# Gate and up of an expert fetched by one transfer into neighbouring rooms of the weight ring

### Which function is being tuned?

```python
grp = argmax(h @ w_grp + b_grp)                      # 4 groups of 8 experts
p_in, top_i = top_k(softmax(in_grp), 2)              # two experts of 32 for each token
...
def expert_block(args):
    x_blk, e = args
    return (silu(x_blk @ w_gate[e]) * (x_blk @ w_up[e])) @ w_down[e]
...
y = segment_sum(yb * slot_w[:, None], slot_tok, num_segments=T + 1)[:T]
```

### What was edited?

Gate and up of an expert are laid side by side in one tensor of 32 x 128 x 8192. In passes 3 to 12 one transfer fetches both, with 128 rows of 32 KB, into two neighbouring rooms; the rooms of the ring are put in another order so that these pairs are neighbours in memory. TensorE's wait for gate is then the wait for the joint transfer, and so is its wait for up. A joint transfer is issued when both rooms are free. The other passes fetch as before, in strips of the joint tensor. SyncE's loop over the passes is written out; TensorE's loop covers passes 3 to 12 (before: 1 to 10); the gain row of the final norm is made in pass 2 (before: pass 11).

```diff
-        slots = [sb(f"slot{s}", [P, SLOT]) for s in range(NSLOT)]
-        XH = sb("XH", [P, 2 * NT * D])
+        SLOTS = sb("SLOTS", [P, NSLOT * SLOT])
+        slots = [SLOTS[:, k * SLOT:(k + 1) * SLOT] for k in (0, 1, 2, 3, 5, 4)]
+        RING_AT = 17472
+        AR = sb("AR", [P, RING_AT + 2 * SLOT])
+        XH = AR[:, RING_AT + SLOT:RING_AT + 2 * SLOT]
...
-        RING = (AR[:, 6144:6144 + SLOT], AR[:, 6144 + SLOT:6144 + 2 * SLOT], slots[0][:, :], slots[1][:, :], slots[2][:, :],
-                slots[3][:, :], slots[5][:, :], slots[4][:, :], AR[:, RING_AT:RING_AT + SLOT], XH[:, :])
+        RING = (XH[:, :], AR[:, 6144:6144 + SLOT], AR[:, 6144 + SLOT:6144 + 2 * SLOT], slots[0][:, :], slots[1][:, :],
+                slots[2][:, :], slots[3][:, :], slots[5][:, :], slots[4][:, :], AR[:, RING_AT:RING_AT + SLOT])
+        WIDE = {9: AR[:, RING_AT:RING_AT + 2 * SLOT], 1: AR[:, 6144:6144 + 2 * SLOT], 3: SLOTS[:, 0:2 * SLOT],
+                5: SLOTS[:, 2 * SLOT:4 * SLOT], 7: SLOTS[:, 4 * SLOT:6 * SLOT]}
...
-        ROWS_PASS = NM - 4
+        ROWS_PASS = 2
+        WIDE_FROM, WIDE_TO = 3, NM - 2
+        is_wide = lambda m: WIDE_FROM <= m < WIDE_TO
...
+        def unit_of(m, kind, k):
+
+            if m == 0:
+                return QUAD * kind + k
+            return UP * m + UP + (2 * k + kind if is_wide(m) and kind < 2 else 2 * kind + k)
+
+        def freed_by(u):
+
+            before = u - NR - (u < APART + NR + 1)
+            if before < 3 * QUAD:
+                return before // QUAD, 0
+            m = before // UP - 1
+            kind = before % UP // 2
+            return (max(kind, 1) if is_wide(m) else kind), m
...
+                    if is_wide(m) and kind == 1:
+                        LOADS[m, 1, k] = LOADS[m, 0, k]
...
+            def pass_units(m, experts, kinds=(0, 1, 2), done=()):
+
+                for kind in kinds:
+                    for k in range(2):
+                        u = unit_of(m, kind, k)
+                        if u in done or (kind == 1 and is_wide(m)):
+                            continue
+                        if kind == 0 and is_wide(m):
+                            wait_freed(u, u + 1)
+                            sp.dma_start(WIDE[ring_of(u)], gate_and_up(experts[k])).then_inc(ring_loaded[ring_of(u)], 16)
+                        else:
+                            wait_freed(u)
+                            ring(u, experts[k])
...
-            with sp.Fori(0, rounds) as g:
-                for i in range(3, PERIOD + 3):
-                    pass_units(i, g)
+            for m in range(2, NM - 2):
+                pass_units(m, pass_experts(m))
...
-            with pe.Fori(0, rounds) as g:
-                for i in range(1, PERIOD + 1):
+            pair(0, 1)
+            pair_in(0, ROWS_PASS)
+            for n in range(2):
+                rows_from(FGC, 6 + n, n)
+            pair_turn(0, ROWS_PASS)
+            pe.wait_ge(sems["gain_taken"], 2)
+            pair_out(0, ROWS_PASS)
+            with pe.Fori(0, (WIDE_TO - WIDE_FROM) // PERIOD) as g:
+                for i in range(WIDE_FROM, WIDE_FROM + PERIOD):
                     pair(g, i)
...
+    laid["moe_w_gate_up_2"] = np.concatenate([gate, up], axis=2)
```

More of the change, by code:

```diff
@@ L156, in build @@
         SM_PIECE, SM_KEY = 16, 16 + 512
-        YT_AT, RING_AT = 17900, 17472
-        AR = sb("AR", [P, RING_AT + SLOT])
+        YT_AT = 17900
         YT = AR[:, YT_AT:YT_AT + KC * T].rearrange("p (a b) -> p a b", b=T)
@@ L270, in build @@
         NU = 3 * NE
-        ROWS_PASS = NM - 4
+        ROWS_PASS = 2
+        WIDE_FROM, WIDE_TO = 3, NM - 2
+        is_wide = lambda m: WIDE_FROM <= m < WIDE_TO
         FIRST_PARTS = ((0, 2), (2, 4), (4, 6), (6, KC))
         REFILLED = tuple(range(APART + 1, APART + QUAD))
+        PARTS_OF_UNIT = {7: 4, 8: 4, 9: 2, **{u: len(FIRST_PARTS) for u in REFILLED}}
         FIRST_BANKS = ((0, 1), (2, 3), (4, 5, 6, 7))
@@ L316, in build, with note_load @@
         PIECES = (SM[:, SM_PIECE:SM_PIECE + 512], AR[:, PIECE_AT:PIECE_AT + 512])
+        LOADS = {}
+        loads_of = [0] * NR
+        def note_load(m, kind, k, n):
+            r = ring_of(unit_of(m, kind, k))
+            loads_of[r] += n
+            LOADS[m, kind, k] = (r, loads_of[r])
+        for m in range(NM - 1):
+            for kind in range(3):
+                for k in range(QUAD if m == 0 else 2):
+                    u = unit_of(m, kind, k)
+                    if (m, kind) == (0, 0) and k == 0 or u == APART or (m == NM - 2 and kind):
+                        continue
+                    if is_wide(m) and kind == 1:
+                        LOADS[m, 1, k] = LOADS[m, 0, k]
+                    else:
+                        note_load(m, kind, k, PARTS_OF_UNIT.get(u, 1))
+        LOADS_IN_ROUND = {}
+        for m in range(WIDE_FROM, WIDE_TO - PERIOD):
+            for kind, k in ((0, 0), (0, 1), (2, 0), (2, 1)):
+                (r, n), (r_next, n_next) = LOADS[m, kind, k], LOADS[m + PERIOD, kind, k]
+                assert r == r_next and LOADS_IN_ROUND.setdefault(r, n_next - n) == n_next - n
         def sorted_from(at, n):
@@ L644, in _, with gate_and_up @@
             fill(3, sb_in[3])
-            kinds = [a[f"moe_w_{w}_2"] for w in ("gate", "up", "down")]
             released = ("gate_filled", "up_filled", "down_filled")
+            def gate_and_up(e):
+                return a["moe_w_gate_up_2"][bass.ds(e, 1)].rearrange("e p n -> p (e n)")
             def matrix(kind, e):
-                return kinds[kind][bass.ds(e, 1)].rearrange("e p n -> p (e n)")
+                if kind < 2:
+                    return gate_and_up(e)[:, kind * SLOT:(kind + 1) * SLOT]
+                return a["moe_w_down_2"][bass.ds(e, 1)].rearrange("e p n -> p (e n)")
             def kind_of(u):
                 return u // QUAD if u < 3 * QUAD else u % UP // 2
-            def pass_of(u):
-                return 0 if u < 3 * QUAD else u // UP - 1
             def ring(u, e):
@@ L676, in _ @@
             sp.wait_ge(sems["mod_filled"], 1)
-            ring(NR, NR % QUAD)
             ring(1, 1)
+            ring(2, 2)
             sp.wait_ge(sems["gate_columns"], 1)
@@ L686, in _ @@
                 sp.wait_ge(sems["qk_filled"], n)
-                ring(2 + u, (2 + u) % QUAD)
+                ring(3 + u, (3 + u) % QUAD)
             def ring_part(u, e, c0, c1):
@@ L695, in _ @@
             sp.dma_start(FIRST_ROOM, matrix(0, 0)).then_inc(sems["first_loaded"], 16)
-            ring_part(8, 0, ROOM_KEPT, SLOT)
+            ring_part(9, 1, ROOM_KEPT, SLOT)
             early_piece(1)
@@ L703, in _, with wait_freed, pass_experts @@
                         sp.wait_ge(sems["filled"], order[r] + 1)
-                    ring_part(6 + u, (6 + u) % QUAD, q * SLOT // 4, (q + 1) * SLOT // 4)
-            ring_part(8, 0, 0, ROOM_KEPT)
+                    ring_part(7 + u, (7 + u) % QUAD, q * SLOT // 4, (q + 1) * SLOT // 4)
+            ring_part(9, 1, 0, ROOM_KEPT)
             sp.wait_ge(sems["x_in_sums"], 1)
             sp.wait_ge(sems["xn_ready"], 2 * NT + 1)
[L708 to L726, removed]
+            ring(10, 2)
+            def wait_freed(*units):
+                for kind, m in sorted({freed_by(u) for u in units}):
+                    sp.wait_ge(sems[released[kind]], m + 1)
+            def pass_experts(m):
+                return [sp.value_load(WHICH[0:1, 2 * m + 2 + k:2 * m + 3 + k], min_val=0, max_val=NE - 1) for k in range(2)]
+            def pass_units(m, experts, kinds=(0, 1, 2), done=()):
+                for kind in kinds:
+                    for k in range(2):
+                        u = unit_of(m, kind, k)
+                        if u in done or (kind == 1 and is_wide(m)):
+                            continue
+                        if kind == 0 and is_wide(m):
+                            wait_freed(u, u + 1)
+                            sp.dma_start(WIDE[ring_of(u)], gate_and_up(experts[k])).then_inc(ring_loaded[ring_of(u)], 16)
+                        else:
+                            wait_freed(u)
+                            ring(u, experts[k])
             sp.wait_ge(sems["place_ready"], 1)
@@ L733, in _ @@
                     ring_part(u, experts[u % 2], c0 * EFF, c1 * EFF)
-            pass_units(1, done=len(REFILLED), experts=experts)
-            pass_units(2)
-            rounds = (NM - 3) // PERIOD
-            with sp.Fori(0, rounds) as g:
-                for i in range(3, PERIOD + 3):
-                    pass_units(i, g)
+            pass_units(1, experts, done=REFILLED)
+            for m in range(2, NM - 2):
+                pass_units(m, pass_experts(m))
             def part_units(m, kind, experts):
[L742 to L745, removed]
+                units = [unit_of(m, kind, k) for k in range(2)]
+                wait_freed(*units)
                 w = SLOT // PARTS[m, kind]
@@ L754, in part_units @@
```

(47 more changed lines are left out.)

### What did one profiled run look like?

The page is one execution under the profiler, slowest core; times in us unless marked ns, Lnnn a source line. Parts: engine busy times, 40 slices in busy tenths (PEclk is TensorE's granted clock), DMA queues, the critical chain, the costliest instruction groups (busy, mean ns, idle before and its releaser), DMA issues.

```text
span 978.2 us, 15590 instructions
## 1 busy us (share of the span) xinstructions
PE 945.9 (97%) x6404; PEld 524.9 (54%) x6404; DVE 466.9 (48%) x865; ACT 201.1 (21%) x448; POOL 29.6 (3%) x89
## 2 busy tenths in 40 slices
PE   8999999999999999999999989999989898889997
PEld 7788977576666665468855433333323333333332
DVE  4466476196665668717643834533322212222214
ACT  3433445211111001315542101111101110101102
POOL 8200000000000000000000000000000000000000
PEclk9999999999999999999999999999989999999999
DMA  9434022684666689774059999999999999999995
GB/s 356 200 100 166 3 87 87 267 328 197 281 275 274 276 338 432 284 301 151 24 194 340 337 431 427 426 427 427 427 425 427 427 427 427 427 428 426 416 414 220
DMA packets 32259, 301.47 MB, mean 308 GB/s; under 512 B 6336, under 2 KB 6464, under 8 KB 14528
## 3 DMA queue, kind: packets, MB, share of 16 engines
q1 hardware_dynamic: 32048, 300.23, 74.9%
q10 hardware_dynamic: 144, 0.26, 0.1%
HBM read 299.43 MB, written 1.05 MB: 307 GB/s over the span
## 4 chain that ended last, share of the span: by engine, by line
PE 81%; DMA 10%; SPq 6%; issue 1%; DVE 1%; ACT 1%; ACTq 0%; DVEq 0%
PE PS L2155 13%; PE PS L1791 11%; PE PS L1384 10%; PE PS L1841 9%; DMA slot<-in_moe_w_up_dram 8%; PE PS L1389 8%; PE PS L2174 7%; SPq L754 6%; PE PS L2125 4%; PE PS L1617 2%; PE PS L1916 2%; PE PS L1738 2%; DMA slot<-in_moe_w_down_dram 2%; PE PS L2100 1%; PE PS L1835 1%
## 5 line engine op out<-in xcount | busy, mean ns | idle before, releaser
L1791 PE MATMUL PS<-XH,slot 128*128 128x256 f32 x512 | 113.0, 379 | 0.0
L1791 PEld LDWEIGHTS PS<-XH,slot 128*128 128x128 f32 x512 | 97.2, 190 | 19.1 <-issue 6.7
L1384 PE MATMUL PS<-XH,slot 128*128 128x256 f32 x432 | 97.3, 382 | 1.7 <-DMA slot<-in_w_in_dram 1.7
L2155 PE MATMUL PS<-slot,ATT 128*32 128x512 f32 x544 | 87.5, 609 | 2.9 <-DMA slot<-in_moe_w_gate_dram 2.9
L2174 PE MATMUL PS<-slot,ATT 128*32 128x512 f32 x576 | 82.4, 621 | 8.1 <-DMA slot<-in_moe_w_up_dram 5.4
L1384 PEld LDWEIGHTS PS<-XH,slot 128*128 128x128 f32 x432 | 80.7, 190 | 15.0 <-issue 2.7
L2155 PE MATMUL PS<-slot,MASKS 128*32 128x512 f32 x576 | 85.2, 594 | 0.5 <-ACT MASKS L1294 0.3
L2155 PE MATMUL PS<-AR,ATT 128*32 128x512 f32 x368 | 73.5, 601 | 6.2 <-issue 4.2
L2785 DVE SCALAR_TENSOR_TENSOR AR<-AR 128x384 f32<-128x384 f32 x112 | 59.9, 612 | 0.0
L2125 PE MATMUL PS<-AR,DIAG 128*128 128x512 f32 x120 | 57.6, 605 | 0.0
L2155 PE MATMUL PS<-AR,MASKS 128*32 128x512 f32 x288 | 56.5, 594 | 0.0
(11 more groups left out here) (510 smaller groups left out, 1286.8 us busy)
## 6 DMA issues: line engine op xcount, KB each, us to landing
slot<-in_moe_w_gate_dram SPq DMA_DIRECT2D x17, 2048.0 KB, 32.9
slot<-in_w_ffn_dram SPq DMA_DIRECT2D x16, 2048.0 KB, 8.4
slot<-in_moe_w_up_dram SPq DMA_DIRECT2D x15, 2048.0 KB, 27.2
slot<-in_moe_w_down_dram SPq DMA_DIRECT2D x15, 2048.0 KB, 32.6
AR<-in_ada_w_dram SPq DMA_DIRECT2D x16, 1536.0 KB, 14.3
AR<-in_moe_w_gate_dram SPq DMA_DIRECT2D x9, 2048.0 KB, 28.5
AR<-in_moe_w_down_dram SPq DMA_DIRECT2D x8, 2048.0 KB, 29.0
AR<-in_moe_w_up_dram SPq DMA_DIRECT2D x7, 2048.0 KB, 34.4
```

Source lines behind the costliest of these rows:

```text
L1384: ins = pe.matmul(dst, w[:, c * width + col:c * width + col + n], HT[:, c, :], start=(c == 0), stop=(c == KC - 1))
L1791: ins = pe.matmul(PS[:, b, (f % 2) * T:(f % 2 + 1) * T], slots[s][:, c * 512 + f * P:c * 512 + (f + 1) * P], HT[:, c, :], start=(opens and ...
L2155: ins = pe.matmul(PS[r0:r1, bank_, :], src[:, r0:r1], w[k][:, at:at + 512], start=start, stop=stop)
```

### What were the times without the change?

| what | us |
|---|---|
| time before, median of 3 runs (979.45 to 981.07) | 979.63 |
| the profiled execution's own time | 979.96 |
| its span in the profile | 978.2 |
| TensorE busy | 945.9 |
| VectorE busy | 466.9 |
| ScalarE busy | 201.1 |
| TensorE idle for DMA of up matrices at the product of line 2174, after 540 us | 8.1 and 3.4 |
| longest single one of these | 2.7 |
| longest idle time of TensorE after 600 us, at 711.76 us, released by nothing that the profile shows | 4.20 |

### What was expected?

Both DMA (29.5 us a pass) and TensorE (25.03 us) could set the end, their order in pass 12 deciding. Terms +6.9, -1.1, -1.4, -0.5, +1.5 gave +5.4, taken as +5.0: 984.6 us, 8 in 10 between 980.6 and 987.2.

### What happened to the run time?

Change in run time: +0.39%.

The changed kernel takes 984.54 us in the median (981.93 to 985.41), the kernel before, on the same chip, 980.20 us (979.45 to 981.33). The ratio is 1.0039, with a 95% interval of 1.0029 to 1.0049: slower by 4.3 us. The profiled execution was the fastest of the six, 981.93 us with a span of 980.2 us; the other five took 984.35 to 985.41 us, and a second profile further down is nearer to them.

What follows compares the result with a forecast made beforehand.

Steps and rivals of the forecast that it cites:

- The mechanism of the forecast: Pass 12: gate must wait for up's landing too; TensorE then has three passes in one piece, downs' landing no longer binds.
- the clock: After a wait of some us TensorE starts at half speed, 8.77 us product against 7.0: +1.5 us.
- reserve of loaded rooms: TensorE begins with loaded rooms, uses them up at about the ninth pass, then waits for DMA in each pass.
- gate of pass 12 behind the landing: Pass 12: gate, run before the last up lands at 897.34, afterwards stands behind that landing: +6.9 us.
- the landing comes earlier: Joint transfers' fewer, longer rows save some 0.05 us each, about 1 us over twenty; -1.1 us in the sum.
- idle times that close: TensorE's 1.40 us idle before the gate at 917.11 and other idle time vanish: -1.4 and -0.5 us.
- The way to the other side: Rate above 433 GB/s, last joint landing 5 us or more earlier, no clock lost: near 978 us; faster by over 0.2%: 0.08.
- the queue stayed fed: Transfers are issued some 30 us ahead of landing; rooms freed one product later cost only about 7 us of that.

### Why was the prediction right?

The forecast was a loss of about 5 us, 984.6 us; measured were 984.54 us and a loss of 4.3 us, and in a second set of runs 983.90 us and a loss of 3.6 us. Two executions of the changed kernel were profiled: the first took 981.93 us, the fastest of all, and the second 984.73 us. The mechanism of the forecast held. Its sum left out one small term and took a chance event, the clock, for certain.

**The main cause of the loss** is the joint wait of pass 12, the last pass fetched by joint transfers: its gate product, 6.9 us long, can no longer run while its up matrices arrive, and nothing behind it waits long enough to make that good. That was the step the forecast rested on, and it is shown three ways. With the joint transfers of passes 7 and 12 alone made separate, and eight passes still fetched jointly, the kernel took 979.09 us (ratio 0.9989). With the joint wait kept and the long rows taken away it took 985.45 us. With every joint transfer made separate and the rest of the change kept it took 980.17 us, the time of before. (Pass 12 alone wasn't tried, as TensorE's loop has one body for passes 7 and 12. That it is 12 and not 7 that costs is read from the traces: after the landing of pass 7 TensorE still waits for DMA in every pass up to 12, and after that of pass 12 no more.)

**Why the loss appears at the end only.** In the passes up to 12 a pass takes TensorE 25.0 us and DMA 29.5 us, so once its reserve of loaded rooms is used up TensorE waits in each pass, whichever product stands behind the wait: in passes 6 to 12 of the changed kernel 1.9 to 4.8 us each. From pass 12's gate on TensorE has three passes. In the first profile it takes 76.15 us for them (894.97 to 971.12), and some 72.6 us of these stand ahead of the last part of the last down, which takes 3.6. DMA has two downs and two whole passes (29.4 MB) left, which ended 68 us after the last up of pass 12 in the kernel before. Before, the first gate of the three passes was already done at that landing, so TensorE came to the last part of the last down 0.25 us before that had landed. Now all three gates stand behind the landing, 72.6 us against 68, and TensorE ends last.

**The sum, term by term**, for the second profile of the changed kernel (execution 984.73 us), whose last scatter starts at 973.93 us against 969.15 us before, so 4.8 us later:

| term | forecast, us | measured, us | from |
|---|---|---|---|
| gate of pass 12 behind the landing | +6.9 | +6.9 | 894.97 to 901.83 us in the first profile, at full clock |
| half-speed stretch after the wait | +1.5 | +1.7 | 8.77 against 7.07 us |
| the landing comes earlier | -1.1 | -1.3 | 896.08 against 897.34 us |
| idle times that close | -1.9 | -1.9 | 1.40, 0.25 and 0.25 us, none of them left |
| the end of a product, where an idle time closed | 0 | -0.6 | three times 0.2 us, see below |
| sum | +5.4 | +4.8 | |

The term that the forecast left out stands beside each idle time that closed. A product is busy for 7.07 us, but the next one starts 6.9 us after it did, so 0.2 us of it overlap; ahead of an idle time they don't. From the start of pass 12's down to the start of pass 13's gate it is 8.48 us before (908.63 to 917.11), of which 1.40 are idle, and 6.89 us in the second profile (915.94 to 922.83). The other two places show the same 0.2 us.

The sum had no room for the spread of two of its terms. In the first profile (981.93 us) the same product ran wholly at full clock, 7.07 us, and the landing came 2.4 us earlier than before; there the loss was 2.0 us. The clock is a toss here: after 3.98 us of idle the granted clock of the next 5 us was 0.71, after 2.50 us it was 1.00, and in the kernel before one product after 2.71 us took 8.77 us and another after 2.71 us ran at 0.59 to 0.63 us per matmul, the full-speed length. The Trainium skill, in "TensorE: Matmul & The Clock Gate", section "What's actually happening", says that the clock sits behind a gate which passes all pulses or half of them, by how busy the engine has been. The traces agree: but for a few at the changes, matmuls of this form show two lengths, 0.59 to 0.64 us and 1.02 to 1.09 us.

**The earlier landing.** The forecast took 417 GB/s (920 to 930 us of the kernel before) for the rate at 4 KB rows, against 427 at 16 KB, scaled the fall to the halving of the rows' number and came to 0.05 us a transfer, 1.1 us in all. The reading of that window was wrong: of its 4.17 MB only a third came in 4 KB rows (357 packets), the rest in 8 KB rows (330 packets). Windows of the kernel before in which the weights come in one kind of row, 8 KB in the first and 4 KB in the second (the last number is GB/s):

```profile
930.00:940.00 10.00, 10.00 (x70) 3.70 (x66) 1.67 (x5) 2.14 (x4) 0.00 (x0) 1.00 1.01 419
...
950.00:955.00 5.00, 5.00 (x68) 1.98 (x64) 0.84 (x2) 1.09 (x2) 0.00 (x0) 1.00 1.03 406
```

Scaled in the same way, 419 and 406 GB/s give an estimate of 1.7 to 1.9 us for the twenty transfers (those late transfers are also smaller, which no run parts from the rows). Measured from the first product of pass 1, so that what happened before drops out, the last up of pass 12 released TensorE after:

| kernel | us |
|---|---|
| before (897.34 - 586.42) | 310.92 |
| every transfer separate (896.54 - 585.54) | 311.00 |
| joint wait, 16 KB rows (896.42 - 585.21) | 311.21 |
| changed, first profile (894.97 - 585.74) | 309.23 |
| changed, second profile (896.08 - 586.03) | 310.05 |

So 0.9 to 1.7 us come from the joint transfers (0.7 and 0.4 us more of the earlier landing were there at pass 1 already). The forecast's 1.1 lies inside, partly by luck, as the line that it was scaled from was misread. Over 600 to 890 us the mean rate is 429 GB/s with them and 427 without. In "DMA: Bandwidth & Descriptors", section "Why small descriptors are slow", the Trainium skill names fixed costs for each packet and each descriptor; that the rate rises with half as many rows agrees with it in direction. The same page, section "Where 436 GB/s comes from", puts the ceiling of the SBUF ports at 435.2 GB/s; the 433 GB/s of the best 50 us stay below it. For transfers from HBM to SBUF the same section names a lower limit, about 358 GB/s; the 427 to 429 GB/s held over 290 us by this one core are above it, and the measurement decides.

**The way to the other side** (a rate above 433 GB/s that brings the last joint landing 5 us forward) didn't come: over 290 us the rate is 429, and the best 50 us of both profiles had 432 and 433, and the landing came 1.3 and 2.4 us earlier.

**What missed.** The forecast said that TensorE's reserve of loaded rooms is used up at about the ninth pass. In the kernel before that is so: the first DMA wait after 600 us is at 778.57 us, in pass 8, the ninth as they are numbered from 0. In the changed kernel it is at 717.65 us, in pass 6 (690.08 us, pass 5, in the second profile), since gate now asks for the ups too, and the forecast made no allowance for that. This changed nothing in the sum: those waits are in the stretch that DMA sets. The same holds for an idle time of about 4 us that nothing in the profile releases: it stands ahead of the gate of pass 6 in the kernel before (4.20 us) and ahead of that of pass 8 where every transfer was made separate (3.85 us), each time the first pass of the second round of TensorE's loop. No run here shows its cause. And the queue stayed fed, as forecast: the DMA share is 1.00 to 1.01 in every window from 600 to 900 us, although rooms are freed a product later.

### What carries over to other kernels?

Joining two transfers also joins their waits. Where the transfer engines set the pace that cost nothing here, until the last pass that waits: from there, add up the compute that stands behind the joint landing and compare it with the transfers still to come; here 72.6 us (to the last part of the last down) against 68. Take the benefit of the longer rows in the passes before and fetch the last joint pass in the order in which its matrices are used; here, with pass 7 changed along with it, that turned a loss of 3.6 to 4.3 us into a gain of 1.2 us, which is only just clear of the spread (ratio 0.9989, 0.9980 to 0.9999).

### What did the runs show of the hardware?

- Rows of 32 KB in place of 16 KB lift a saturated stream from 427 to 429 GB/s over 290 us (433 at best over 50 us), with two thirds of the bytes in such rows. In the kernel before, a window with 8 KB rows had 419 GB/s and windows with 4 KB rows 406 to 408 (the transfers were smaller too).
- With 16 KB strips taken out of rows that are 32 KB apart the stream kept 426 to 428 GB/s: the pitch costs nothing that shows.
- Six executions of the changed kernel, in whose profiles TensorE ends last, differed by 3.5 us (981.93 to 985.41), and six of the kernel before by 1.9 us. In the second set it was the other way about: five of the changed kernel differed by 1.6 us, twenty of the kernel before by 2.3 us. So a wider spread of the changed kernel isn't shown. Between the two profiles that were taken the difference was 1.7 us of half-speed clock and a landing 1.1 us later.
- A product of 64 matmuls is busy for 7.07 us, and the next one starts 6.9 us after it did, where no idle time parts them; where one does, 0.2 us are lost beyond the time that the profile shows as idle.
